# An encoder's second mixer stage: transposing the residual unscaled, and one token-stationary pass for rank rows and memory queries

## The edit

TensorE transposes `xres` itself, so `hT1` holds the residual times the gains without the tokens' inverse deviation. That factor (`tok_r`) is put on results: by ScalarE on the rank rows, memory queries, v and the gate as they leave PSUM. q and k stay unscaled: v carries the square of the factor (its own and k's), and q's comes behind the GLA, where the variance of the output norm is multiplied by the square (`tok_o`) and the gate gets the factor once more. Rank rows and memory queries come from one product per token tile, the tile being stationary and 288 weight columns moving; small transposes bring them to features on the partitions. The first q and k block is made between those steps, ahead of `z`. Two idle matmuls at the end of the first expert stage go, and pairs of semaphores become one each.

```diff
@@ TensorE
             def experts(l):
...
-                if l == 0:
-                    keep_warm(2, 2)
...
-            transposes(3, xs)
+            for a in range(TT):
+                pe.wait_ge(first.added, NQ * 4 - 1 + a)
+                transpose_tile(3, xres, a, NBANK[3][a])
             pe.wait_ge(n_hT, TT * 4)
             arrived(landed_r)
-            for k in range(KC):
+            for a in range(TT):
+                for k in range(KC):
+                    t = pe.matmul(ps[:, 5 + a, 0:288], hT1[:, k, a * P:(a + 1) * P], rw1[:, k, :], start=k == 0, stop=k == KC - 1)
+                t.then_inc((rq_mm, ring_used)[a], 1)
+            arrived(landed_qk1[0])
+            arrived(landed_qk1[1])
+
+            def qk_rows(j, t_):
+
+                for k in range(KC):
+                    t = pe.matmul(ps[:, 4 + j, t_ * T:(t_ + 1) * T], qkw1[t_][j][:, k, :], hT1[:, k, :],
+                                  start=k == 0, stop=k == KC - 1)
+                return t
+
+            qk_rows(0, 0)
+            for a in range(TT):
+                pe.wait_ge(rq_cp, a + 1)
                 for h in range(HG):
-                    t = pe.matmul(ps[32 * h:32 * h + 32, 4, 0:T], rw1[:, k, 0:32], hT1[:, k, :],
-                                  start=k == 0, stop=k == KC - 1, tile_position=(0, 32 * h))
-            t.then_inc(r_mm, 1)
+                    t = pe.matmul(ps[32 * h:32 * h + 32, 7, a * P:(a + 1) * P], rq1[:, a, 0:32], ident,
+                                  start=True, stop=True, tile_position=(0, 32 * h))
+            t.then_inc(rq_tr, 1)
             for m in range(MPAIR):
-                for k in range(KC):
-                    t = pe.matmul(ps[:, 5, m * T:(m + 1) * T], rw1[:, k, 32 + m * P:32 + (m + 1) * P], hT1[:, k, :],
-                                  start=k == 0, stop=k == KC - 1)
-            t.then_inc(ring_used, 1)
+                for a in range(TT):
+                    t = pe.transpose(ps[:, 5, m * T + a * P:m * T + (a + 1) * P], rq1[:, a, 32 + m * P:32 + (m + 1) * P], ident)
+            t.then_inc(rq_tr, 1)
+            qk_rows(0, 1).then_inc(gq_mm, 1)
             pe.wait_ge(r_cp, 1)
             pe.wait_ge(s_gate, GATES)
...
             t.then_inc(z_mm, 1)
-            arrived(landed_qk1[0])
-            arrived(landed_qk1[1])
             pe.wait_ge(mq_cp[1], 1)
-            for j in range(3):
...
+            for j in range(1, 3):
+                qk_rows(j, 0)
+                t = qk_rows(j, 1)
+                t.then_inc((gq_mm, ring_used)[j - 1], j)
@@ ScalarE
             norm(3)
-            act_e.wait_ge(r_mm, 1)
-            nc.scalar.copy(rT, ps[:, 4, 0:T]).then_inc(r_cp, 1)
-            act_e.wait_ge(ring_used, B1 + 1)
+            act_e.wait_ge(s_tok1, 1)
+            for a in range(TT):
...
+                nc.scalar.mul(rq1[:, a, :], ps[:, 5 + a, 0:288], tok_r[:, a:a + 1]).then_inc(rq_cp, 1)
+            act_e.wait_ge(rq_tr, 1)
+            nc.scalar.copy(rT, ps[:, 7, 0:T]).then_inc(r_cp, 1)
+            act_e.wait_ge(rq_tr, 2)
             nc.scalar.copy(mqT1.rearrange("p m t -> p (m t)"), ps[:, 5, :]).then_inc(mq_cp[1], 1)
...
-                nc.scalar.copy(v1[:, i // 2, (i % 2) * 384:(i % 2) * 384 + 384], ps[:, i % 2, 0:384]).then_inc(v_cp[1], 1)
+                nc.scalar.mul(v1[:, i // 2, (i % 2) * 384:(i % 2) * 384 + 384], ps[:, i % 2, 0:384],
+                              tok_v[:, i // 2:i // 2 + 1]).then_inc(v_cp[1], 1)
...
-                nc.scalar.copy(g1[:, i // 2, (i % 2) * 384:(i % 2) * 384 + 384], ps[:, i % 2, 0:384]).then_inc(g_cp, 1)
+                nc.scalar.mul(g1[:, i // 2, (i % 2) * 384:(i % 2) * 384 + 384], ps[:, i % 2, 0:384],
+                              tok_r[:, i // 2:i // 2 + 1]).then_inc(g_cp, 1)
@@ VectorE
-            scale_tokens(3, xs)
             for a in range(TT):
                 columns(3, a, hT1)
+            norm_scale(3)
+            link(V.tensor_tensor(tok_v, tok_r, tok_r, ALU.mult))
+            V.tensor_scalar(tok_o, tok_v, 1.0 / DV, None, ALU.mult).then_inc(s_tok1, 1)
             dve.wait_ge(z_mm, 1)
...
-                link(V.tensor_tensor(g1[:, a, :], g1[:, a, :], sig1[:, a, :], ALU.mult))
+                link(V.scalar_tensor_tensor(g1[:, a, :], g1[:, a, :], tok_r[:, a:a + 1], sig1[:, a, :], ALU.mult, ALU.mult))
...
-                V.tensor_scalar(st[:, 72 + HG * a:76 + HG * a], st[:, 64 + HG * a:68 + HG * a], 1.0 / DV, EPS,
+                V.tensor_scalar(st[:, 72 + HG * a:76 + HG * a], st[:, 64 + HG * a:68 + HG * a], tok_o[:, a:a + 1], EPS,
                                 ALU.mult, ALU.add).then_inc(o_var, 1)
```

More of the change, by code:

```diff
@@ L52 @@
 LGB, POSB, CNTB = (4, 6), (5, 7), 2
-XS_NTH = {0: 0, 1: 1, 3: 2}
+XS_NTH = {0: 0, 1: 1}
 N1 = NPAIR + MPAIR
@@ L166, in build @@
         rT = xs[:, :, :].rearrange("p a d -> p (a d)")[:, 1792:2048]
+        rq1 = cut(work, 0, TT, 288)
+        tok_r, tok_v, tok_o = (st[:, i:i + TT] for i in (54, 16, 20))
         hTs, mixTs = (hT0, hT1), (mixT0, mixT1)
@@ L246, in build @@
         mq_mm = sem("mq_mm")
-        r_mm, r_cp, z_mm, z_sb = sem("rank_mm"), sem("rank_cp"), sem("z_mm"), sem("z_biased")
+        s_tok1 = sem("token_scale")
+        rq_mm, rq_cp, rq_tr = sem("rank_and_mq_rows_mm"), sem("rank_and_mq_rows"), sem("rank_and_mq_tr")
+        r_cp, z_mm, z_sb = sem("rank_cp"), sem("z_mm"), sem("z_biased")
         gq_mm, gq_cp = sem("gla_qk_mm"), sem("gla_qk_cp")
@@ L266, in build @@
         sel_a0 = sem("first_group_tile0_selected")
-        rt_mm = [sem(f"logits{i}") for i in range(2)]
+        rt_mm = sem("logits")
         rt_d = sem("exp_in")
         rt_e = sem("exp_out")
-        rt_m = [sem(f"routed{i}") for i in range(2)]
-        rt_p = [sem(f"positions{i}") for i in range(2)]
-        rt_n = [sem(f"rounds{i}") for i in range(2)]
+        rt_m = sem("routed")
+        rt_p = sem("positions")
+        rt_n = sem("rounds")
         again = [sem(f"positions_kept_and_last_group_selected_again{i}") for i in range(2)]
@@ L362, in build @@
         free0 = {7: (at_o, N1), 8: (at_o, N1), 1: (ring_used, 3), 2: (ring_used, 3), 3: (ring_used, 4), 4: (ring_used, 5),
-                 5: (ring_used, 6), 0: (ring_used, PRE0), 6: (ring_used, PRE0), 9: (rt_mm[0], 2)}
+                 5: (ring_used, 6), 0: (ring_used, PRE0), 6: (ring_used, PRE0), 9: (rt_mm, 2)}
         free1 = {3: (ring_used, B1 + 3), 9: (ring_used, B1 + 3), 0: (ring_used, B1 + 8), 1: (ring_used, B1 + 8),
                  2: (ring_used, B1 + 8), 7: (ring_used, B1 + 8), 10: (m_tr, 1), 8: (m_tr, 2), 4: (ring_used, PRE1), 6: (ring_used, PRE1),
-                 5: (rt_mm[1], 2)}
+                 5: (rt_mm, 4)}
         first, more = Quads("first"), Quads("more")
@@ L462, in further @@
             def further(l, n0):
-                sp.wait_ge(rt_n[l], 1)
+                sp.wait_ge(rt_n, l + 1)
                 lo, hi = rounds(sp, l)
@@ L678, in logits @@
                                   start=k == 0, stop=k == KC - 1)
-                t.then_inc(rt_mm[l], 1)
+                t.then_inc(rt_mm, 1)
             def positions0(l):
-                pe.wait_ge(rt_m[l], 1)
-                pe.matmul(ps[:, POSB[l], 0:NE], tri, msk[:, 0, :], start=True, stop=True).then_inc(rt_p[l], 1)
+                pe.wait_ge(rt_m, 2 * l + 1)
+                pe.matmul(ps[:, POSB[l], 0:NE], tri, msk[:, 0, :], start=True, stop=True).then_inc(rt_p, 1)
             def positions1(l):
                 pe.matmul(ps[:, POSB[l], NE:2 * NE], ones, msk[:, 0, :], start=True, stop=False)
-                pe.wait_ge(rt_m[l], 2)
-                pe.matmul(ps[:, POSB[l], NE:2 * NE], tri, msk[:, 1, :], start=False, stop=True).then_inc(rt_p[l], 1)
+                pe.wait_ge(rt_m, 2 * l + 2)
+                pe.matmul(ps[:, POSB[l], NE:2 * NE], tri, msk[:, 1, :], start=False, stop=True).then_inc(rt_p, 1)
             def counts(l):
                 pe.matmul(ps[:, CNTB, 0:NE], ones, msk[:, 0, :], start=True, stop=False)
-                pe.matmul(ps[:, CNTB, 0:NE], ones, msk[:, 1, :], start=False, stop=True).then_inc(rt_p[l], 1)
+                pe.matmul(ps[:, CNTB, 0:NE], ones, msk[:, 1, :], start=False, stop=True).then_inc(rt_p, 1)
             def pick(a, ks):
@@ L813, in further @@
             def further(l):
-                pe.wait_ge(rt_n[l], 1)
+                pe.wait_ge(rt_n, l + 1)
                 lo, hi = rounds(pe, l)
@@ L1157, in further @@
             def further(l):
-                act_e.wait_ge(rt_n[l], 1)
+                act_e.wait_ge(rt_n, l + 1)
                 lo, hi = rounds(act_e, l)
@@ L1217, in _ @@
             norm(3)
-            act_e.wait_ge(r_mm, 1)
-            nc.scalar.copy(rT, ps[:, 4, 0:T]).then_inc(r_cp, 1)
-            act_e.wait_ge(ring_used, B1 + 1)
+            act_e.wait_ge(s_tok1, 1)
+            for a in range(TT):
+                if a == 0:
+                    act_e.wait_ge(rq_mm, 1)
+                else:
+                    act_e.wait_ge(ring_used, B1 + 1)
```

(20 more changed lines are left out.)

## What the kernel has to compute

```python
def rms_norm(x, g):
    return x * rsqrt(mean(x * x, -1) + 1e-6) * g

for i in range(2):
    h = rms_norm(x, norm_mix[i])
    mkv = rms_norm(mem, mem_norm) @ w_mem_kv[i]
    if i == 0:
        mix, mq = neighbourhood_attention(h @ na_w_in[0])   # q, k, v, mq
    else:
        q, k, v, g, r_f, r_b, mq = split(h @ gla_w_in[0])   # 384, 384, 768, 768, 16, 16, 256
        log_a = log_sigmoid(r @ gate_up[d] + gate_bias[d]) / 16         # d: forward, backward
        o = gla(q * 96**-0.5, k, v, log_a_f) + flipped(gla(..., log_a_b))   # linear in v
        mix = rms_norm(o, out_norm) * silu(g)
    x = x + concat(mix, memory_attention(mq, mkv)) @ w_out[i]
    x = x + experts(rms_norm(x, norm_ffn[i]))   # top group, top 2 experts
return rms_norm(x, final_norm)
```

## The kernel as it stood

| | |
|---|---|
| Median of 3 runs | 1201.1 us (1200.58 to 1205.04) |
| Profiled execution, its span | 1201.04 us, 1199.2 us |
| PE, DVE, ACT busy | 862.1, 235.7, 166.7 us |
| Chain that ended last | DMA 48%, PE 45%, DVE 3%, ACT 1% |

### Profiler output for the unedited kernel

One profiled execution on the slowest core, in us unless ns is written; L12 is line 12 of the kernel. 1 busy time (PEld: TensorE's weight loads), 2 busy tenths in 40 slices (PEclk: granted clock), 3 DMA queues, 4 the chain that ended last, 5 costly groups with the idle time before them and its releaser, 6 DMA issues.

```text
span 1199.2 us, 11542 instructions
## 1 busy us (share of the span) xinstructions
PE 862.1 (72%) x5104; PEld 407.1 (34%) x5104; DVE 235.7 (20%) x430; ACT 166.7 (14%) x342; POOL 12.8 (1%) x9
## 2 busy tenths in 40 slices
PE   7999989473876574746689999865665656565656
PEld 6677553121522121212257655421212221222222
DVE  2334252010011010101026443410101010101012
ACT  2234211000000000000026331100000000000002
POOL 0300000000000000000000000000000000000000
PEclk9999989787888887878899999997878787878789
DMA  9984569999999999999998019999999999999996
GB/s 350 269 302 163 206 248 427 428 427 427 421 427 427 427 428 428 427 427 427 412 300 345 28 32 398 409 429 428 428 428 427 427 428 428 427 427 427 427 421 246
DMA packets 78262, 444.01 MB, mean 370 GB/s; under 512 B 31872, under 2 KB 41216, under 8 KB 55552
## 3 DMA queue, kind: packets, MB, share of 16 engines
q1 hardware_dynamic: 77488, 441.83, 90.4%
q10 hardware_dynamic: 720, 1.39, 0.3%
HBM read 442.15 MB, written 1.05 MB: 370 GB/s over the span
## 4 chain that ended last, share of the span: by engine, by line
DMA 48%; PE 45%; DVE 3%; issue 2%; ACT 1%; SPq 1%; DVEq 0%; ACTq 0%
DMA ring<-in_moe_w 47%; PE ps L741 12%; PE ps L745 7%; PE ps L619 5%; PE ps L655 4%; PE ps L878 4%; PE ps L941 2%; PE ps L810 2%; PE ps L727 1%; PE ps L628 1%; PE ps L647 1%; PE ps L638 1%; PE ps L700 1%; PE ps L677 1%; PE ps L605 1%
## 5 line engine op out<-in xcount | busy, mean ns | idle before, releaser
L741 PE MATMUL ps<-ring,work 128*32 128x512 f32 x2048 | 259.4, 665 | 170.6 <-DMA ring<-in_moe_w 162.1
L745 PE MATMUL ps<-ring,work 128*32 128x512 f32 x1024 | 139.8, 703 | 109.4 <-DMA ring<-in_moe_w 106.7
L741 PEld LDWEIGHTS ps<-ring,work 128*32 128x32 f32 x2048 | 77.1, 121 | 341.8 <-issue 341.7
L745 PEld LDWEIGHTS ps<-ring,work 128*32 128x32 f32 x1024 | 37.6, 126 | 199.8 <-issue 191.1
L1513 DVE TENSOR_TENSOR xres<-xres,ps 128x512 f32<-128x512 f32 x64 | 44.0, 687 | 286.1 <-PE ps L810 286.1
L1506 DVE TENSOR_TENSOR work<-work,ps 128x512 f32<-128x512 f32 x16 | 11.0, 688 | 274.1 <-PE ps L741 274.1
L619 PE MATMUL ps<-ring 128*128 128x384 f32 x192 | 63.7, 489 | 0.0
L727 PE MATMUL ps<-xs,work 128*128 128x512 f32 x112 | 54.1, 628 | 10.1 <-issue 9.5
L810 PE MATMUL ps<-work 128*128 128x512 f32 x128 | 59.2, 605 | 0.0
L655 PE MATMUL ps<-ring 128*128 128x512 f32 x120 | 54.1, 598 | 0.0
L1155 ACT COPY work<-ps 128x512 f32<-128x512 f32 x32 | 18.8, 586 | 235.6 <-PE ps L745 235.6
(11 more groups left out here) (217 smaller groups left out, 656.3 us busy)
## 6 DMA issues: line engine op xcount, KB each, us to landing
ring<-in_moe_w SPq DMA_DIRECT2D x190, 2048.0 KB, 31.9
ring<-in_w_out SPq DMA_DIRECT2D x4, 2048.0 KB, 17.9
ring<-in_na_w_in SPq DMA_DIRECT2D x6, 1024.0 KB, 12.0
ring<-in_gla_w_in SPq DMA_DIRECT2D x1, 6144.0 KB, 19.8
ring<-in_na_w_in SPq DMA_DIRECT2D x1, 4096.0 KB, 19.7
ring<-in_moe_w SPq DMA_DIRECT2D x4, 1024.0 KB, 23.8
ring<-in_na_rpb SPq DMA_DIRECT2D x12, 192.0 KB, 5.6
ring<-in_gla_w_in SPq DMA_DIRECT2D x6, 384.0 KB, 4.5
```

Of the source, the lines that this page charges most:

```text
L741: return pe.matmul(ps[32 * e:32 * e + 32, 4 + m, :], xsel[:, k, 32 * e:32 * e + 32], w, start=k == 0, stop=k == KC - 1, tile_position=(0, ...
L745: return pe.matmul(ps[32 * e:32 * e + 32, 6 + half, :], actT[:, j, 32 * e:32 * e + 32], w, start=j == 0, stop=j == 3, tile_position=(0, 32 ...
```

## On the chip

About level: a run takes 0.20% more time than it did.

The kernel after the change takes 1203.91 us (median of 12 runs, 1201.81 to 1205.29), the one before 1201.3 us in the same sessions: a ratio of 1.0020, with a 95% interval of 1.0012 to 1.0028. It is slower by 2.6 us, a fifth of a per cent. Timed again later, it took 1203.97 against 1201.07 us, with a ratio of 1.0016 (1.0006 to 1.0027). The profiled execution took 1205.27 us, its span is 1203.4 us.

What follows compares the result with a forecast made beforehand. TensorE bounds the stage up to the gated linear attention's outputs, which free the weight stream's slots. Of 5.1 us gained early, waiting for the softmax leaves 0.2 us: 1201.2 us, range 1198.8 to 1204.5.

Steps and rivals of the forecast that it cites:

- the rival: q and k weights land late, wait over 3 us halves TensorE's clock: some 1205 us; slower by over 0.5%, chance 0.08.
- The head: Stage start without token scaling: normed columns 3.3 us earlier, products 1.8 us saved, q and k rows 5.1 us earlier.
- The gain turned into waiting: TensorE before the memory softmax's transposes: 5 us turned into waits on ScalarE and VectorE, 0.2 us gained.
- The sum on the chain: VectorE and ScalarE, gate products to softmax: 1.9 us later, softmax near 671.0 against 2.1 us slack, 0.2 us gained.
- it goes on at about the old time: TensorE at the transposes behind the memory softmax: resumes at about the old time, 0.2 us gained.

## Looking back

### Why the prediction held within its range, and which step was left to the rival

The measured 1203.9 us lies within the forecast range of 1198.8 to 1204.5 us, but only 0.6 us from its slow end, and 2.7 us above the forecast of 1201.2 us. The range reached that far because of the rival that it named, some 1205 us, and not because the sum was right. The cause of the 2.6 us lost is that the gate products were put behind the first q and k block: the chain of decays and softmax that they start moved past TensorE's slack, so TensorE waits 3.3 us, and the granted clock falls at that wait, so that the work behind it runs at half speed for some 3 to 6 us. With the gate products put back ahead of that block, and all the rest of the change kept, the kernel took 1196.99 us, against 1200.86 before.

- **The head.** Transposing the residual unscaled was to bring the columns with features on the partitions from 616.72 to 613.4 us; they stood at 613.29. (The 609.81 us that the forecast took for the complete residual is its first token tile; the second followed at 610.65.) The pass of 288 columns was estimated at 8.0 us and took 8.03. The small transposes took 1.15 instead of 1.0 us. The q and k rows ended at 645.0 us, where 644.4 had been forecast. This part was right, and the run with the gate products put back shows its worth: 3.9 us of the head's gain reach the end.
- **The gain turned into waiting.** The prediction said that the gate products would end at 630.4 instead of 628.53 us, the softmax at 671.0, and TensorE wait about 3 us for it. They ended at 631.0 and 671.5 us, and the wait was 3.29 us. With the gate products moved alike in the kernel before, without any of the other changes, it took 1208.64 us, 7.8 us more: their place is the cause, and not the added copies or transposes.
- **The sum on the chain** was mis-sized slightly. It forecast 0.2 us gained at the transposes behind the softmax. Counted from the moment at which the first token tile is complete, they started 0.7 us later than before in one profile and 0.2 us later in another. In the first of them TensorE had waited 0.29 us for the q and k weights ahead of the first block; in a copy of the kernel with three idle matmuls in the later wait it waited 0.78 us there, and the transposes stood 1.1 us later. The prediction had named that wait, but only in its rival.
- **The step that failed** is of the same kind: "it goes on at about the old time". The sum took the work behind the wait as lasting what it had lasted. The profile after shows PEclk at 0.50 from 672 to nearly 678 us, eight transposes in 1.94 instead of 1.04 us, and from there to the output projection 47.02 instead of 44.10 us. That the clock falls in a wait of over 3 us stood in the sentence on the slower end, and it should have been part of the sum: the wait was forecast, and the trace before showed half clock from 804 us on (0.54), after TensorE had stood idle since 800.9 us.
- **The test by filling.** With three idle matmuls in the wait of the kernel after, the clock stayed at 1.00, that stretch took 44.26 us, and the time was 1201.75 us where the unaltered kernel took 1203.97 in the same rounds (1201.07 before). In the kernel before with only the gate products late, the same filling went with 1205.9 us instead of the 1208.64 of an earlier session. The medians go the same way each time, and the stretch behind the wait shows why; but in each of these two comparisons the intervals of the ratios to before overlap.
- **What stays open** is the clock's share in the average execution. The profiles put it at 2.9, 1.6 and 2.6 us. Of the pair timed together the medians lie 2.2 us apart and the means 1.4 us, the ratios to before, 1.0016 and 1.0009, have intervals that overlap, and an earlier timing of the filled copy gave 1.0015. In the profiles the chain and the wait for weights account for 0.2 to 1.1 us. The second profile of the unaltered kernel has a further 2.4 us behind the start of the output projection, of which the cause is not shown.

That the end follows the output projection, because the weight stream can start only then, fits all eight profiles: where the output projection moved by between -4.2 and +7.5 us against the first tile's completion, the medians moved by -3.9 to +7.8. It is not exact: from the output projection to the end the profiles differ by up to 2.4 us.

### What to carry to other kernels

When work is reordered on the busiest engine, look for the product that feeds the longest chain on the other engines and see what is now ahead of it: eight small products of 1.1 us in all, put behind 7 us of others, were enough to lose a gain of 3.9 us and more. Read the slack of the engine at the place where that chain comes back (here 2.1 us) before counting a gain ahead of it. If a wait of some 3 us on TensorE remains in the forecast, count the lower clock behind it as a term of the sum, or remove the wait.

### What the runs showed of the hardware

A wait of 3.3 us in a stage that is otherwise dense was enough for the granted clock to fall to 0.50 in all three profiles that had such a wait: in two of them before the wait was over, in one 0.7 us after work had begun again. A shorter wait was enough elsewhere. In the routing of the second expert stage TensorE waits 2.62 us in all eight profiles, with small work around it, and in all eight the clock falls to 0.50 there, in the kernel before too (PE busy, PEclk, DMA share, GB/s):

```profile
754.00:756.00 2.00, 0.17 (x2) 1.00 0.95 385
756.00:758.00 2.00, 1.33 (x7) 0.60 1.04 442
758.00:760.00 2.00, 2.00 (x12) 0.55 0.96 410
```

In the kernel before, gaps of 1.5 us at the head of the mixer stage left the clock at 1.00, and so did the 0.6 to 0.7 us that remained with the filling.

How long the fall lasted differed between two profiles of the same kernel: about 6 us in one and 3 us in the other, and the work behind the wait took 2.9 and 1.6 us longer. The Trainium skill, "TensorE: Matmul & The Clock Gate", Part 1, says that the number of matmuls run at the lower clock at the start of a kernel varies from run to run, by the phase of the clock gate's monitor at that moment. These two profiles show the like behind a wait in the middle of a kernel. The wide scatter of the unfilled kernel (1200.19 to 1206.32 us) may come from it, but no profile shows which of its executions had which fall, and in the first timing the kernel before, whose profile has no fall in this stretch, scattered from 1200.38 to 1205.04 us.
